# A decoder layer on eight cores: x loaded in column chunks, the input projection moved ahead of the memory projection, mLSTM statistics taken during PSUM evacuation

**Trace summary.** One profiled execution on the slowest core, in us unless ns is written; L12 is line 12 of the kernel. 1 busy time (PEld: TensorE's weight loads), 2 busy tenths in 40 slices (PEclk: granted clock), 3 DMA queues, 4 the chain that ended last, 5 costly groups with the idle time before them and its releaser, 6 DMA issues.

```text
span 1153.0 us, 13513 instructions; the slowest of 8 cores (1135.6 to 1153.0 us)
## 1 busy us (share of the span) xinstructions
PE 836.7 (73%) x3753; PEld 366.2 (32%) x3812; DVE 499.2 (43%) x1052; ACT 415.8 (36%) x815; POOL 179.3 (16%) x149
## 2 busy tenths in 40 slices
PE   0399443899838787978499989665566665559995
PEld 0244111344322222222144445243232322224442
DVE  0410341556645664545211011058566676634543
ACT  0213660111124644434112337245564555522221
POOL 5000001233300000000100000000010112136666
PEclk9989995899958999787799999867656556569998
DMA  9920009000000000000522100000000006323552
GB/s 140 177 30 1 1 0 132 14 1 1 0 1 1 1 1 1 1 1 0 72 34 46 24 27 33 1 1 1 1 2 1 1 1 88 59 92 111 162 149 109
DMA packets 23577, 43.73 MB, mean 38 GB/s; under 512 B 1744, under 2 KB 15184, under 8 KB 23376
## 3 DMA queue, kind: packets, MB, share of 16 engines
q0 software_dynamic: 17296, 23.33, 13.3%
q1 hardware_dynamic: 6208, 19.53, 5.4%
HBM read 56.75 MB, written 8.39 MB: 56 GB/s over the span
## 4 chain that ended last, share of the span: by engine, by line
PE 60%; DVE 12%; ACT 9%; issue 9%; DMA 7%; POOL 2%; DVEq 1%; ACTq 0%; POOLq 0%
PE ps L232 57%; ACT arena L235 8%; DMA arena<-w_in 7%; DVE arena L730 2%; PE ps L772 2%; DVE arena L530 1%; DVE arena L777 1%; DVE arena L722 1%; DVE arena L451 1%; DVE arena L743 1%; POOL arena L238 1%; ACT arena L740 1%; DVE arena L692 1%; DVE arena L537 1%; DVE arena L697 1%
## 5 line engine op out<-in xcount | busy, mean ns | idle before, releaser
L232 PE MATMUL ps<-arena 128*128 128x512 bf16 (+5 forms) x3198 | 726.2, 375 | 244.0 <-ACT arena L235 55.4
L232 PEld LDWEIGHTS ps<-arena 128*128 128x128 bf16 (+2 forms) x3248 | 319.6, 107 | 606.3 <-issue 352.9
L235 ACT ACTIVATE arena<-ps 128x512 bf16<-128x512 f32 (+1 forms) x274 | 154.1, 599 | 225.5 <-PE ps L232 219.9
L235 ACT ACTIVATE arena<-arena 128x256 bf16<-128x256 f32 (+6 forms) x138 | 85.3, 654 | 115.6 <-DVE arena L831 90.1
L297 DVE CAST arena<-ps 128x512 bf16<-128x512 f32 (+2 forms) x67 | 41.2, 621 | 120.4 <-PE ps L232 116.0
L530 DVE TENSOR_TENSOR arena<-arena 128x512 f32<-128x512 f32 x112 | 77.5, 692 | 36.4 <-ACT arena L235 28.1
L295 ACT CAST arena<-ps 128x512 bf16<-128x512 f32 (+2 forms) x67 | 35.0, 529 | 112.3 <-PE ps L232 105.7
L232 PE MATMUL ps<-triAB,ident 128*128 128x512 bf16 (+1 forms) x200 | 72.1, 386 | 0.4 <-issue 0.3
L733 ACT CAST arena<-arena 128x257 bf16<-128x257 f32 x120 | 47.7, 408 | 66.5 <-DVE arena L730 54.4
L781 POOL TENSOR_TENSOR arena<-arena 128x512 bf16<-128x512 f32 x32 | 36.3, 1155 | 202.7 <-DVE arena L777 202.6
L426 POOL TENSOR_TENSOR arena<-arena 128x512 bf16<-128x512 f32 x32 | 40.5, 1265 | 93.5 <-DVE arena L425 93.5
(11 more groups left out here) (105 smaller groups left out, 498.5 us busy)
## 6 DMA issues: line engine op xcount, KB each, us to landing
arena<-w_in POOLq DMA_DIRECT2D x10, 1024.0 KB, 15.7
arena<-x SPq DMA_DIRECT2D x16, 512.0 KB, 5.4
y<-arena SPq DMA_DIRECT2D x16, 512.0 KB, 3.7
arena<-xT POOLq DMA_DIRECT2D x4, 1024.0 KB, 19.6
arena<-w_out POOLq DMA_DIRECT2D x4, 1024.0 KB, 19.0
arena<-w_kv POOLq DMA_DIRECT2D x2, 1024.0 KB, 31.6
arena<-pos POOLq DMA_DIRECT2D x1, 1024.0 KB, 21.1
arena<-memT POOLq DMA_DIRECT2D x1, 512.0 KB, 31.0
```

Source lines behind the costliest of these rows:

```text
L232: S.add('pe', lambda e: e.matmul(out, lhsT, rhs, start=start, stop=stop), reads, writes)
L235: S.add(eng, lambda e: e.activation(out=out, in_=in_, func=func, **kw), reads, writes)
```

**Starting point.**

| | before |
|---|---|
| time, median of 2 runs | 1149.95 us (1143.66 to 1156.25) |
| time of the profiled execution | 1154.55 us |
| its span, slowest core | 1153.0 us |
| busy: PE, DVE, ACT, POOL | 836.7, 499.2, 415.8, 179.3 us |
| PE busy / granted clock, 0 to 30 us | 0.00 us / 1.00 |
| PE busy / granted clock, 60 to 90 us | 29.89 us / 0.92 |
| scan of head 0, 778 to 805 us: DVE, ACT, PE busy / clock | 24.71, 16.00, 15.55 us / 0.82 |
| scan of a later head, 910 to 940 us: DVE, ACT, PE busy / clock | 22.29, 15.68, 18.09 us / 0.56 |
| 1 MB landings of the first stage, in the order of issue | xT x4, pos, w_kv, memT (0.5 MB), w_kv, w_in x2 |

**Task.**

```python
proj = x @ w_in                                   # 1024 -> 5120
x_m, z_m, q_a, k_a, v_a, z_a, q_c, z_c = split(proj)
# memory attention: kv = mem @ w_mem_kv (256 tokens); softmax(q_c k_m) v_m * silu(z_c)
# MoBA attention: rotary, block-sparse causal, top 3 blocks of 256; * silu(z_a)
# mLSTM: x_conv = silu(causal_conv(x_m)); q, k, v by 4x4 block-diagonal weights, 4 heads of 256
...
mu = jnp.mean(h, axis=-1, keepdims=True)          # over the 256 columns of a head
var = jnp.mean(jnp.square(h - mu), axis=-1, keepdims=True)
h = (h - mu) * lax.rsqrt(var + LN_EPS) * mlstm_norm_g
out_m = (h + mlstm_skip * x_conv) * silu(z_m)
y = layer_norm(alpha * x + concat([out_m, out_a, out_c]) @ w_out)
```

**Change tried.** x comes in four transfers of 512 columns instead of four of two row blocks each, and the loads are ordered x chunk 0, positions, w_in block, x chunks 1 to 3, second w_in block, w_kv, mem, w_kv. The first projection goes through the x chunks in its outer loop, and both projections stand ahead of the memory projection. In the scan bn_stats and bn_aggr are gone: ScalarE reads bank 2 three times, as a copy with a sum, as a square with a sum, and for column 256; mean and variance are worked out once per head from the sums. The cast of the state goes to GpSimd.

```diff
--- before.py
+++ after.py
@@ -237,8 +237,7 @@
         def dma(q, out, in_, reads, writes):
             S.add(q, lambda e: e.dma_start(out=out, in_=in_), reads, writes, dma=True)
 
-        for kc2 in range(4):
-            dma('pool', xT[:, 2 * kc2:2 * kc2 + 2, :], xT_v[:, 2 * kc2:2 * kc2 + 2, :], [], [('xT', 2 * kc2), ('xT', 2 * kc2 + 1)])
+        dma('pool', xT[:, :, 0:512], xT_v[:, :, 0:512], [], [('xT', 0)])
         for dst, src, nm in [(bg, bg_d, 'bg'), (invf, invf_d, 'invf'), (convw, convw_d, 'convw'), (convb, convb_d, 'convb'),
                              (normg, ng_d, 'normg'), (skipv, sk_d, 'skipv')]:
             dma('sp', dst[:], src, [], [nm])
@@ -278,14 +277,14 @@
             bank_rr[0] += 1
             return b
 
-        def inproj_fm(wbuf, wkey, evac, nchunk=4, banks=(0, 4)):
-            for c in range(nchunk):
-                for j in range(4):
-                    b = next_bank(*banks)
-                    for kc in range(8):
-                        mm(ps[b][:], wbuf[:, kc, c * P:(c + 1) * P], xT[:, kc, j * 512:(j + 1) * 512], kc == 0, kc == 7,
-                           [wkey, ('xT', kc)], [('ps', b)])
-                    evac(c, j, ps[b], ('ps', b))
+        def inproj_fm(wbuf, wkey, evac, nchunk=4, banks=(0, 4), jouter=False):
+            order = [(c, j) for j in range(4) for c in range(nchunk)] if jouter else [(c, j) for c in range(nchunk) for j in range(4)]
+            for c, j in order:
+                b = next_bank(*banks)
+                for kc in range(8):
+                    mm(ps[b][:], wbuf[:, kc, c * P:(c + 1) * P], xT[:, kc, j * 512:(j + 1) * 512], kc == 0, kc == 7,
+                       [wkey, ('xT', j)], [('ps', b)])
+                evac(c, j, ps[b], ('ps', b))
 
         evac_rr = [0]
 
@@ -329,12 +328,25 @@
         t2b = view(o, [P, 2, 512], F32); o += 4096
         assert o <= ARENA_BYTES
 
+        dma('pool', wA[:], w_in_v[:, :, 4096:4608], [], ['wA'])
+        for j in range(1, 4):
+            dma('pool', xT[:, :, j * 512:(j + 1) * 512], xT_v[:, :, j * 512:(j + 1) * 512], [], [('xT', j)])
+        dma('pool', wB[:], w_in_v[:, :, 4608:5120], [], ['wB'])
         dma('pool', wC[:], w_kv_v[:, :, 0:512], [], ['wC'])
         dma('pool', memT[:], memT_v, [], ['memT'])
         dma('pool', wD[:], w_kv_v[:, :, 512:1024], [], ['wD'])
-        dma('pool', wA[:], w_in_v[:, :, 4096:4608], [], ['wA'])
-        dma('pool', wB[:], w_in_v[:, :, 4608:5120], [], ['wB'])
-
+
+        def ev_qc(c, j, pst, pkey):
+            copy_evac(qc[:, c, j * 512:(j + 1) * 512], pst[:], [pkey], [('qc', c, j)])
+
+        def ev_silu(cbase):
+            def f(c, j, pst, pkey):
+                dst = cat[:, cbase + c, j * 512:(j + 1) * 512]
+                act(dst, pst[:], AF.Silu, [pkey], [('cat', cbase + c, j)])
+            return f
+
+        inproj_fm(wA, 'wA', ev_qc, jouter=True)
+        inproj_fm(wB, 'wB', ev_silu(12))
         for h in range(4):
             b = next_bank(0, 4)
             for kc in range(8):
@@ -346,17 +358,6 @@
                 mm(ps[b][:], memT[:, kc, mc * P:(mc + 1) * P], wD[:, kc, :], kc == 0, kc == 7, ['wD', 'memT'], [('ps', b)])
             copy_evac(vm[:, mc, :], ps[b][:], [('ps', b)], ['vm'])
 
-        def ev_qc(c, j, pst, pkey):
-            copy_evac(qc[:, c, j * 512:(j + 1) * 512], pst[:], [pkey], [('qc', c, j)])
-
-        def ev_silu(cbase):
-            def f(c, j, pst, pkey):
-                dst = cat[:, cbase + c, j * 512:(j + 1) * 512]
-                act(dst, pst[:], AF.Silu, [pkey], [('cat', cbase + c, j)])
-            return f
-
-        inproj_fm(wA, 'wA', ev_qc)
-        inproj_fm(wB, 'wB', ev_silu(12))
 
         it = 0
         for h in range(4):
@@ -431,13 +432,13 @@
             b = next_bank(0, 4)
             for kc in range(8):
                 mm(ps[b][:], wbuf[:, kc, c * P:(c + 1) * P], xT[:, kc, j * 512:(j + 1) * 512], kc == 0, kc == 7,
-                   [wkey, ('xT', kc)], [('ps', b)])
+                   [wkey, ('xT', j)], [('ps', b)])
             evac(c, j, ps[b], ('ps', b))
 
         def va_tile(i):
             b = next_bank(0, 4)
             for kc in range(8):
-                mm(ps[b][:], xT[:, kc, i * P:(i + 1) * P], wB[:, kc, :], kc == 0, kc == 7, ['wB', ('xT', kc)], [('ps', b)])
+                mm(ps[b][:], xT[:, kc, i * P:(i + 1) * P], wB[:, kc, :], kc == 0, kc == 7, ['wB', ('xT', i // 4)], [('ps', b)])
             S.add('act', lambda e, i=i, b=b: e.copy(va[:, i, :], ps[b][:]), [('ps', b)], [('va', i)])
 
         evq, evk, evz = ev_rot(qa, 'qa'), ev_rot(ka, 'ka'), ev_silu(8)
@@ -584,8 +585,9 @@
         Sm = view(o, [P, 2, P]); o += 512
         hnb = view(o, [P, 2, 4, 256]); o += 4096
         tg = view(o, [P, 2, 512], F32); o += 4096
-        st6 = view(o, [P, 16, 6], F32); o += 384
-        mv = view(o, [P, 16, 2], F32); o += 128
+        junk = view(o, [P, 256]); o += 512
+        s1a = view(o, [P, 16], F32); o += 64
+        s2a = view(o, [P, 16], F32); o += 64
         sm = [view(o + 64 * q_, [P, 16], F32) for q_ in range(8)]; o += 512
         assert o <= ARENA_BYTES, o
         xm = view(OFF_XM, [P, 8, 2051])
@@ -730,26 +732,30 @@
                         S.add('dve', lambda e, dc=dc, bD=bD: e.scalar_tensor_tensor(
                             C32[:, dc, 0:257], C32[:, dc, 0:257], gdec[:, col:col + 1], ps[bD][:, 0:257], ALU.mult, ALU.add),
                             [('C32', dc), ('ps', bD), 'gdec'], [('C32', dc)])
-                    S.add('act', lambda e, dc=dc: e.copy(Cbf[:, i % 2, dc, 0:257], C32[:, dc, 0:257]), [('C32', dc)], [('Cbf', i % 2, dc)])
+                    S.add('pool', lambda e, dc=dc: e.tensor_copy(Cbf[:, i % 2, dc, 0:257], C32[:, dc, 0:257]), [('C32', dc)], [('Cbf', i % 2, dc)])
             mm(ps[2][:, 0:257], Sm[:, k, :], vaug[:, i, 0:257], True, i == 0, [('Sm', k), ('vaug', i), 'vones'], [('ps', 2)])
             if i > 0:
                 par = (i - 1) % 2
                 for dc in range(2):
                     mm(ps[2][:, 0:257], qTh[:, dc, tsl], Cbf[:, par, dc, 0:257], False, dc == 1,
                        [('qTh', i // 4), ('Cbf', par, dc)], [('ps', 2)])
-            S.add('act', lambda e: e.copy(tot32[:, i, :], ps[2][:, 0:257]), [('ps', 2)], [('tot', i)])
+            act(tot32[:, i, 0:256], ps[2][:, 0:256], AF.Copy, [('ps', 2), 's1a'], [('tot', i), 's1a'], accum_out=s1a[:, i:i + 1])
+            act(junk, ps[2][:, 0:256], AF.Square, [('ps', 2), 's2a'], ['junk', 's2a'], accum_out=s2a[:, i:i + 1])
+            S.add('act', lambda e: e.copy(tot32[:, i, 256:257], ps[2][:, 256:257]), [('ps', 2)], [('tot', i)])
 
         def p1_stats(i):
-            S.add('dve', lambda e: e.bn_stats(st6[:, i, :], tot32[:, i, 0:256]), [('tot', i)], [('st6', i)])
-            S.add('dve', lambda e: e.bn_aggr(mv[:, i, :], st6[:, i, :]), [('st6', i)], ['mv'])
+            pass
 
         def batch(h):
             einv_h = einv.rearrange("p (i h) -> p i h", h=4)[:, :, h]
             dn_v = tot32[:, :, 256]
-            mean_v = mv[:, :, 0]
-            var_v = mv[:, :, 1]
+            mean_v, var_v, ex2_v = sm[5], sm[6], sm[7]
             tk_ = [('tot', i) for i in range(16)]
             V = 'dve'
+            S.add(V, lambda e: e.tensor_scalar(mean_v, s1a, 1.0 / 256.0, None, ALU.mult), ['s1a'], ['mv'])
+            S.add(V, lambda e: e.tensor_scalar(ex2_v, s2a, 1.0 / 256.0, None, ALU.mult), ['s2a'], ['ex2'])
+            S.add(V, lambda e: e.tensor_tensor(var_v, mean_v, mean_v, ALU.mult), ['mv'], ['var'])
+            S.add(V, lambda e: e.tensor_tensor(var_v, ex2_v, var_v, ALU.subtract), ['ex2', 'var'], ['mv'])
             S.add(V, lambda e: e.scalar_tensor_tensor(absd, dn_v, -1.0, dn_v, ALU.mult, ALU.max), tk_, ['absd'])
             S.add(V, lambda e: e.tensor_tensor(mcl, absd, einv_h, ALU.max), ['absd', 'einv'], ['mcl'])
             S.add(V, lambda e: e.tensor_tensor(v2, mcl, mcl, ALU.mult), ['mcl'], ['v2'])
@@ -783,6 +789,8 @@
 
         for h in range(4):
             setup(h)
+            S.add('pool', lambda e: e.memset(s1a, 0.0), [], ['s1a'])
+            S.add('pool', lambda e: e.memset(s2a, 0.0), [], ['s2a'])
             p1_front(h, 0)
             for i in range(16):
                 if h > 0 and i % 4 == 0:
```

**Outcome.** New time over old: 1.013, so slower.

| | before | after |
|---|---|---|
| time, median | 1154.95 us (10 runs) | 1168.94 us (13 runs) |
| ratio, with its 95% interval | | 1.013 [1.0085, 1.0175] |
| span of the profiled execution, slowest core | 1153.0 us | 1159.4 us |
| busy: PE, DVE, ACT, POOL | 836.7, 499.2, 415.8, 179.3 us | 841.5, 471.8, 421.0, 226.6 us |

The kernel is 1.3% slower: by the medians 14 us. The ratio leaves out disturbed executions, whose cores showed a lower clock on one die; the medians do not.

What follows compares the result with a forecast made beforehand. The prediction took late first loads to bound the start and, after the change, single PSUM bank 2 to bound the scan: 1150 - 21 + 19 + 10 = 1158 us, range 1122 to 1190, within 2% at 0.45.

Steps and rivals of the forecast that it cites:

- The start: Input projection: three 1 MB transfers, about 20 us after 14 us set-up, let TensorE begin near 34 us; 16 to 25 saved, say 21.
- The bank's round: mLSTM scan, PSUM bank 2: 0.92 us hold, three matmuls and hand-offs make 1.96 us; about 0.3 more a chunk, 19 over 64.
- the hand-offs: mLSTM scan, within the round of PSUM bank 2: two hand-offs of 0.14 and 0.22 us.
- The rest: mLSTM scan: casts queue behind GpSimd's products in three heads, each head gets four more small VectorE operations; 10 us added.
- The case named for a clearly slower end: mLSTM scan: accumulating passes far dearer than plain copies, 0.75 us lost per chunk, 48 us, 1187 us; slower by over 2%: 0.32.

**Why the prediction was right in its direction and short in its sizes.**

**The main cause.** The change gains 27 us at the start and loses 42 us in the mLSTM scan and its end, so the kernel goes from 1154.95 to 1168.94 us (ratio 1.013). The loss is the hold of a single PSUM bank: ScalarE reads each chunk's output three times, 1.29 us in place of one 0.37 us copy, and the next chunk's matmuls into that bank wait for the third. With nothing changed but the outputs going to two banks in turn, the scan took 218.5 us instead of 266.0 and the kernel 1122.01 us. The same second bank in a kernel with the single copy left the scan at 226.6 us against 226.5.

The Trainium skill, "PSUM — Partial Sum Buffer", section "Summary: rules for kernel authors", advises that a matmul running while PSUM is read should target a different bank (or at least a different quadrant), with semaphores guarding by bank. This kernel guards by bank, and its traces show what that costs when there is only one: TensorE waited 50.8 us for the last pass with one bank and 2.9 us with two.

**The forecast** was 1158 us, within 2% of before, as a gain at the start eaten up by a longer hold of bank 2. The result, 1168.94 us, lies in its range of 1122 to 1190 us, and the mechanism was the right one. The step that was off is the size of its terms, in both directions:

- *The start was put at 21 us saved, with TensorE beginning near 34 us; it saved 27.* The first projection began at 26.5 us. The estimate let all three transfers wait for 14 us of set-up and then share the queue's average pace. In the trace the DMA engines moved 86 GB/s from 0 to 12 us, about the 1 MB of x chunk 0, so two transfers were left, and the w_in block landed 14.17 us after 12.04. From there 304 matmuls ran as one piece of 64.08 us, as forecast, and with the memory projection at its end. With this part alone the kernel took 1125.45 us against 1155.13 beside it, so no later loss shows.
- *The bank's round, from one chunk's matmuls into the bank to the next chunk's, was put at 1.96 us and the loss at 19 us over the scan; it was 2.33 us and the scan lost 39.* This is the largest miss. The three ScalarE operations were priced as plain ones, 0.37 + 0.37 + 0.18 = 0.92 us. Each accumulating pass is followed by an accumulator read of 0.19 us, part of it overlapped, so that a pass with its read takes 0.48 us on the chain; with the gaps between them the hold is 1.29 us. The three matmuls took 0.82 us to their end where 0.68 had been reckoned from an average of 17. Together (1.29 - 0.92) + (0.82 - 0.68) = 0.51 us a round; the hand-offs, counted as 0.14 + 0.22 = 0.36 (the rows named for them show only the 0.22), came to about 0.2.
- *The rest was put at 10 us for casts behind GpSimd's products and small VectorE operations; little of it came from there.* With the casts on GpSimd and the statistics on VectorE the scan took 227.7 us, 1.2 us more than with the casts on ScalarE. The stretch from the last mask to the last normalisation grew by 3.3 us, from 17.4 to 20.7, and this too is the hold: the masks run ahead of the matmuls that wait for the bank, and with two banks the stretch took 17.8 us.
- *The case named for a clearly slower end, accumulating passes far dearer than plain copies, 0.75 us lost per chunk, 48 us and 1187 us in all,* was nearer to the scan than the forecast: 39.1 / 64 = 0.61 us a chunk.

The sum with the measured terms: -27.2 + 39.1 + 3.3 = +15.2 us. The medians differ by 14.0, and the ratio's interval is 10 to 20 us of 1154.95. This sum leaves out the MoBA stage, which the change does not touch and which was 8.5 us shorter in the profiled execution after, the fastest of the 13; the last section returns to it.

That the total came within 11 us is in part luck: the start was 6 us better than forecast, the scan and its end 13 us worse, and the two misses cancel in part. The forecast also started from 1150 us, the median of two runs, where ten gave 1154.95.

**What taking work from the busiest engine was worth.** Before, VectorE was the fullest engine of the scan (158.59 of 228 us), and the change took 27.7 us from it. Yet without the hold the scan gained only 8.0 us by it (226.5 with VectorE's statistics and one bank, 218.5 with fused statistics and two; 9.2 us from the 227.7 that had the casts on GpSimd too). Most of that came in the first head, where no normalisation of an earlier head is put between the chunks. Its masks, first with VectorE's statistics and one bank (only the first stage changed), then with fused statistics and two banks:

```profile
757.47 0.35 DVE L723 SCALAR_TENSOR_TENSOR arena<-ps,arena,triT 128x128 bf16<-128x128 f32 x1
...
759.14 0.35 DVE L723 SCALAR_TENSOR_TENSOR arena<-ps,arena,triT 128x128 bf16<-128x128 f32 x1
```

```profile
764.88 0.34 DVE L725 SCALAR_TENSOR_TENSOR arena<-ps,arena,triT 128x128 bf16<-128x128 f32 x1
...
766.12 0.34 DVE L725 SCALAR_TENSOR_TENSOR arena<-ps,arena,triT 128x128 bf16<-128x128 f32 x1
```

A chunk fell from 1.67 to about 1.25 us there, and the head's 16 masks from 24.46 us (749.74 to 774.20) to 18.48 us (752.62 to 771.10). In a later head four chunks with one normalisation group took 11.22 us with VectorE's statistics (881.52 to 892.74) and 10.97 us with fused ones (889.18 to 900.15): there VectorE's time was not the limit. With the single bank and fused statistics the same four chunks took 13.84 us (914.69 to 928.53).

The Trainium skill, "ScalarE: Activation LUTs", section "What it computes", says that an activation can give an accumulator output. In this trace that output was an instruction of its own behind the pass, 194 ns a time, 128 times in the scan.

**What to carry to other kernels.**

Before a reduction is fused into the evacuation of a PSUM bank, add up how long the bank is then held, with the accumulator reads and the gaps between dependent passes, and set matmuls + hold + hand-offs against the present time of a chunk; here that was 0.82 + 1.29 + 0.2, 2.3 us, against 1.67. If it is longer, give the output a second bank first, or the longer hold can cost more than the saved work on the other engine brings. Sums of busy time do not show this: ScalarE's busy time in the scan rose by 2.7 us and the stage by 39. When a change has several parts, look at each stage by itself: here a gain of 27 us stood beside a loss of 42 us that hid it.

**What was not expected of the hardware.**

- The cast of 128x257 float32 to bfloat16 took 403 ns on GpSimd (120 of them, 45.9 us) and 408 ns on ScalarE (47.7 us). Moved without the fused statistics it cost the scan 1.2 us and showed nothing in the time.
- The granted clock was lower in the kernel that waited for the bank. In the scan of the changed kernel the mean granted clock was 0.54 of full speed, and in the same work with two banks it was 0.64, with PE busy 146.49 of 266 us in the one and 138.79 of 219 in the other. From 880 to 910 us of the changed kernel it was 0.50, the lower level of 1.2 GHz, with PE busy 15.74 of 30 us. In the first head it was 0.84 before (779 to 804 us), 0.50 in the changed kernel (744 to 776 us) and 0.85 with two banks (753 to 771 us). How much of the scan's 39 us is matmuls at the lower level, no run separates from the wait; with the second bank both went.
- MoBA's scores, which the change does not touch, took 232.4 to 247.8 us on the eight cores of the kernel before and 224.6 to 238.3 us after. The granted clock goes with it. From the windows of the kernel before, 320 to 540 us, on the core with 232.6 us and the one with 247.8 us:

```profile
core 2: us, PE busy (x) PEld busy (x) DVE busy (x) ACT busy (x) POOL busy (x), PEclk, DMA share, GB/s
320.00:540.00 220.00, 171.23 (x691) 61.83 (x704) 126.28 (x227) 107.14 (x194) 0.00 (x0) 0.91 0.00 1
...
core 4: us, PE busy (x) PEld busy (x) DVE busy (x) ACT busy (x) POOL busy (x), PEclk, DMA share, GB/s
320.00:540.00 220.00, 170.58 (x640) 58.95 (x652) 117.40 (x215) 101.16 (x184) 0.00 (x0) 0.84 0.00 1
```

The clock was 0.91 on one and 0.84 on the other with the same program. The stage's 8.5 us bring the stages' sum of +15.2 us to +6.7, near the 6.4 us by which the profiled spans of before and after differ. In the profiled executions of the four other kernels with the new first stage it took about 231 to 235 us (medians over the cores), also less than the 237.0 before; whether the new order has a part in that, no run settles. The scan is the firmer measure here: it agreed within 1.0 us between the cores of each kernel.
